# Rows of the past asked for ahead of a tile's turn, weight quarters spread, two row copies moved to GpSimd

## The chip, the cores and the metric

The kernel runs on all 8 cores of one Trainium2 chip. Each core runs the same program on its own slice. The metric is the device time in microseconds (us) of the slowest core; three timed runs before the change gave 411.38, 411.75 and 417.07, median 411.75 us.

## The reference

One block of a streaming encoder over 4096 rows of 1024 columns, in three groups of heads: gated linear attention (GLA), sliding-window attention, and cross-attention to a memory of 256 rows. What matters here is GLA: its state carries over from all earlier rows.

```python
proj = rms_norm(x, g_norm[l]) @ w_in[l]
(gq, gk, gv, gz, g_lr, sq, sk, sv, sz, xq, xz) = jnp.split(proj, split_idx, axis=-1)
log_a = jax.nn.log_sigmoid((g_lr @ w_a2[l] + b_a[l]).astype(jnp.float32)) / GLA_TAU
b = jnp.cumsum(la, axis=2)                    # la: log_a in chunks of 64 rows
k_dec = k * jnp.exp(b_end[:, :, None] - b)
u = jnp.einsum('bnshk,bnshv->bnhkv', k_dec, v)
g_end = jnp.exp(b_end)
def step(state, xs):
    g_c, u_c = xs
    return g_c[..., None] * state + u_c, state
```

The three groups' outputs go through gates, one output projection, the residual and a last RMS norm.

## The kernel before

A core owns 512 rows (4 tiles of 128). Each engine has its own hand-written program, and the engines meet in semaphores only. The order of everything below is the order in which the source calls its helpers.

**The stage of the past.** Before its own rows a core works through up to 28 tiles of earlier rows, nearest first, to know the GLA state that it starts from. `NEAR = 15` tiles are always done (the rest only if the decay leaves something, which a flag read at run time decides). This stage lies between about 10 and 155 us of the span. For tile i:

- SyncE (SP) loads 128 rows of x, 512 KB, into one of two buffers (`past_load`, L485, destination `gates`). It first waits for the squares of tile i-2 (`ss`) and for its low halves (`xlo`), which free the buffer.
- ScalarE (ACT) squares them (L857); VectorE (DVE) makes the mean (`past_mean`, L1337); GpSimd (POOL) raises it to the power -1/2 (`past_pow`, L673); ACT makes the fp16 high halves (L872), DVE the low halves (`past_low`, L1345).
- SP turns both halves with a DMA transpose from SBUF into the buffers `hT_hi` / `hT_lo` (`past_turn`, L503). It waits for `xlo` of tile i, `xhi` of tile i, and `ps` of tile i-2.
- TensorE (PE) multiplies the turned halves by the weights `w_pk` for keys and decays (`past_project` and `past_project_rest`, 24 matmuls), turns a narrow piece of the result that DVE makes (`p_lr`, L1355), multiplies that (z), and ACT and DVE make the log decays `la` from z (DVE `past_la`, L1368).
- Row 0 of `la` is then saved (L1373, `la_first`) and overwritten with the sum of all nearer decays (L1375, `nearer`), both on DVE in `past_la`. PE sums the decays with one matmul (`past_cum`, proj<-la,after). ACT takes the exponential (L900), DVE brings `nearer` up to date (L1383) and makes the decayed keys (`past_kdec`, L1410 to L1415), PE adds their products with the rows into the state (`past_sum`, 24 matmuls).

In iteration i of its loop PE does past_sum of tile i-1, z of tile i+1, then the projection of tile i+2, then past_cum of tile i+1. DVE in the same iteration goes p_lr of i+1, nearer and kdec of i, `past_low` of i+3, `la` of i+1, `past_mean` of i+4. Pieces of another job lie between these.

**The other job.** The same stage brings in the weights of the core's own projection, seven groups (KVL, SQ, GQK, XQZ, GV, GZ, SZ). Groups of 2 MB come in four quarters of 512 KB (`raw_quarters`, L475). ACT sums their magnitudes (`magnitudes`, L835) and makes their high halves (L848), DVE makes the low halves (`split_low`, L1268). A raw group may come only when its room is free. SP issues all of these DMAs in one queue, in program order: the loop `for i in range(2, NEAR)` is that order.

After the stage come the four own tiles, with PE almost without a gap to the end.

Of the kernel before, what the change touches and what calls it, by code (L numbers as in the profile page):

```python
# [34 lines left out]
NEAR = 15  # L35
# [83 lines left out]
def wait(eng, sem, value):  # L119

    if isinstance(value, int) and value <= 0:
        return
    eng.wait_ge(sem, value)


def build_kernel(nc, x, mem, pos, constants_in, w_groups, w_a2_b, w_mem, w_out, g_final, x_past, x_past_t,
                 mem_t, w_past, out):
    ctx = ExitStack()
    with ctx:
# [26 lines left out]
        la = sb("la", [P, GLA_KW])  # L156
# [310 lines left out]
        def _(sp):  # L467
# [3 lines left out]
            def raw_quarters(g, begin, end):  # L471

                n = KD * GCOLS[g] // 4
                for j in range(begin, end):
                    sp.dma_start(raw_rooms[RAW[g][0]][:, j * n:(j + 1) * n], w_groups[g][:, j * n:(j + 1) * n])\  # L475
                        .then_inc(w_raw_in[RAW[g][0]], 16)
# [14 lines left out]
            def past_turn(i):  # L491

                b, q = xT_buf(i), past
                if i > NEAR:
                    sp.wait_ge(q["ps"], i)
                elif i == NEAR:
                    sp.wait_ge(s["x_hi_s"], 1)
                    sp.wait_ge(s["x_lo_s"], 1)
                else:
                    sp.wait_ge(q["ps"], i - 1)  # L500
                sp.wait_ge(q["xhi"], i + 1)
                sp.wait_ge(q["xlo"], i + 1)
                sp.dma_start(xT_halves[b].rearrange("p a k r -> p (a k) r"), x_split[split_buf(i)].rearrange("p a d -> p (a d)"),  # L503
                             transpose=True).then_inc(xT_past_in[b], 16)
# [14 lines left out]
            raw_load(KVL)  # L519
            sp.dma_start(mem_w[:, 1], w_mem[:, 1]).then_inc(memw_in[1], 16)  # L520
            past_load(2)
            raw_quarters(SQ, 0, 1)
            past_load(3)
            raw_quarters(SQ, 1, 2)

            for i in range(2, NEAR):
                past_turn(i)
                if i + 2 < NEAR:
                    past_load(i + 2)
                if i == 2:  # L530
                    sp.wait_ge(s["halo"], HALO_PS)
                    sp.dma_start(x_in[:, 0, :], x[0:P, :]).then_inc(x_in_s[0], 16)
                    raw_quarters(SQ, 2, 3)
                if i == 3:
                    raw_quarters(SQ, 3, 4)
                if i == 4:
                    raw_quarters(GQK, 0, 2)
                if i == 5:
                    raw_quarters(GQK, 2, 3)
                if i == 6:  # L540
                    raw_quarters(GQK, 3, 4)
                if i == 7:
                    raw_quarters(GZ, 0, 1)
                if i == 8:
                    split_through(sp, KVL)
                    raw_quarters(XQZ, 0, 2)
                if i == 9:
                    raw_quarters(XQZ, 2, 4)
                if i == 10:
                    raw_quarters(GZ, 1, 2)  # L550
                if i == 11:
                    split_through(sp, SQ)
                    raw_quarters(GV, 0, 2)
                if i == 12:
                    raw_quarters(GV, 2, 4)
                if i >= 13:
                    raw_quarters(GZ, i - 11, i - 10)
            split_through(sp, XQZ)
            raw_load(SZ)
            with far_tiles_needed(sp):  # L560
# [45 lines left out]
        def _(pool):  # L606
# [55 lines left out]
            def past_pow(i):  # L662

                q, col = past, past_col(i)
                pool.wait_ge(q["mean"], i + 1)
                if i == 4:
                    pool.wait_ge(s["halo"], HALO_KV)
                    pool.wait_ge(q["krs"], 1)
                if i == 5:
                    pool.wait_ge(q["krs"], 2)  # L670
                wait(pool, q["lr"], i - 3)
                wait(pool, q["xlo"], i - 3)
                g.tensor_tensor(p_rs[:, col], p_ms[:, col], minus_half[:, 0:1], ALU.pow).then_inc(q["rs"], 1)  # L673

            def past_key_scale(i):

                q, col = past, slice(i, i + 1)
                if i == 0:
                    pool.wait_ge(s["past_top_s"], 3)
                pool.wait_ge(q["rs"], i + 1)  # L680
                g.tensor_tensor(p_krs[:, col], p_rs[:, col], past_k_scale, ALU.mult).then_inc(q["krs"], 1)

            def halo_rope():

                heads = qkv[:, 1, SWA_W:SWA_W + SWA_KVW].rearrange("p (h d) -> p h d", d=HD)
                x1, x2 = heads[:, :, 0:ROPE_HALF], heads[:, :, ROPE_HALF:2 * ROPE_HALF]
                shape = [P, SWA_KV, ROPE_HALF]
                c = cos_sin[:, HALO, 0:1, :].to_broadcast(shape)
                sn = cos_sin[:, HALO, 1:2, :].to_broadcast(shape)
                pool.wait_ge(s["cos_done"], 1)  # L690
                pool.wait_ge(s["halo"], HALO_KV)
                for i, (a, b) in enumerate(((x1, c), (x2, sn), (x2, c), (x1, sn))):
                    g.tensor_tensor(rope_t[:, i, 0:SWA_KV], a, b, ALU.mult).then_inc(s["halo"], 1)
                pool.wait_ge(s["halo"], HALO_ROPE_T)
                g.tensor_tensor(x1, rope_t[:, 0, 0:SWA_KV], rope_t[:, 1, 0:SWA_KV], ALU.subtract)\
                    .then_inc(s["halo"], 1)
                g.tensor_tensor(x2, rope_t[:, 2, 0:SWA_KV], rope_t[:, 3, 0:SWA_KV], ALU.add)\
                    .then_inc(s["halo"], 1)

            past_pow(0)  # L700
            past_key_scale(0)
            past_pow(1)
            past_key_scale(1)
            for b in range(MB):
                memory_pow(b)
            for i in range(2, NEAR):
                past_pow(i)
                if i == 4:
                    halo_rope()
            row_pow(Tile(0, 0))  # L710
            with far_tiles_needed(pool):
                for i in range(NEAR, PAST):
                    past_pow(i)

            def body(n, project, attend, first=False, last=False):
                t = n.moved(-1)
# [466 lines left out]
        def _(dve):  # L1183
# [179 lines left out]
            def past_la(i):  # L1363

                q = past
                dve.wait_ge(q["log"], 3 * (i + 1))
                wait(dve, q["sums"], i)
                v.scalar_tensor_tensor(out=la[:], in0=z_ps, scalar=0.0, in1=la_e[:], op0=ALU.min, op1=ALU.subtract)\  # L1368
                    .then_inc(q["la"], 1)

                wait(dve, q["nearer"], i)
                dve.wait_ge(q["la"], 3 * i + 1)
                v.tensor_copy(la_first, la[0:1, :]).then_inc(q["la"], 1)  # L1373
                dve.wait_ge(q["la"], 3 * i + 2)
                v.tensor_copy(la[0:1, :], nearer).then_inc(q["la"], 1)  # L1375

            def past_nearer(i):

# [138 lines left out]
            memory_keys()  # L1517
            past_mean(2)
            split_past(6, 8)
            past_la(1)  # L1520
            past_low(2)
            past_mean(3)
            past_low(3)
            group_bound(KVL)
# [955 lines left out]
```

## Time and profile before

| | |
|---|---|
| median of three timed runs | 411.75 us |
| the profiled execution | 415.35 us |
| its slowest core (7): span, first to last instruction | 413.6 us |
| spans of all cores | 406.3 to 413.6 us |
| PE busy | 372.8 us, 90% |
| DVE busy | 273.5 us, 66% |
| ACT busy | 210.3 us, 51% |
| POOL busy | 47.4 us, 11% |
| DMA moved | 51.54 MB, mean 125 GB/s |

A busy PE is not PE at its peak. The page's row of DMA shares in 40 slices reads 7 to 9 tenths (once 5) in its first 13 slices, in the stage of the past, and mostly under 3 behind slice 16; PE's row has its only values below 9, but for the last slice, among the first 15. Line numbers are those of the kernel before.

### The profile page before, as it was taken

The page shows a single profiled execution, that of the slowest core. Times are in us where ns is not written, and L with a number is a line of the kernel's source. Part 1 is how long each engine was busy: PE and PEld are TensorE (multiplying, and loading weights), DVE is VectorE, ACT ScalarE, POOL GpSimd, SP SyncE. Part 2 cuts the span into 40 slices and gives each one's busy share as a digit, 9 for nine tenths or more (in the row PEclk, how much of TensorE's full clock was granted, in tenths as well). Part 3 has the DMA queues.
Part 4 walks back from the last instruction along what each step waited for, and adds up shares of the span by engine and source line. Part 5 has one row for each costly group of instructions (what it writes and reads, how often), then busy time and mean ns, then how long its engine had stood idle before and what let it go on. Part 6 is the DMA issues. An engine that isn't in the chain of part 4 may idle for free.

```text
span 413.6 us, 7222 instructions; the slowest of 8 cores (406.3 to 413.6 us)
## 1 busy us (share of the span) xinstructions
PE 372.8 (90%) x2613; PEld 234.0 (57%) x2613; DVE 273.5 (66%) x687; ACT 210.3 (51%) x375; POOL 47.4 (11%) x114
## 2 busy tenths in 40 slices
PE   0898688899787979999999999999999999998993
PEld 0686565677565756574545566455654555455541
DVE  4689258699696796569537635673558378985532
ACT  3175468697775679472258553632252573532210
POOL 4020040020010000020020102010110110022000
PEclk9999999999999899999999999999999999999999
DMA  7995899989899550304023410000067021001102
GB/s 166 324 336 207 200 208 213 249 207 250 267 242 219 139 199 8 108 0 154 0 103 104 126 78 2 0 2 2 1 230 280 0 103 51 2 0 52 52 8 95
DMA packets 37306, 51.54 MB, mean 125 GB/s; under 512 B 28417, under 2 KB 28434, under 8 KB 35602
## 3 DMA queue, kind: packets, MB, share of 16 engines
q1 hardware_dynamic: 37266, 51.03, 44.0%
q8 instruction: 23, 0.38, 0.4%
q14 instruction: 17, 0.14, 0.1%
HBM read 42.11 MB, written 2.10 MB: 107 GB/s over the span
## 4 chain that ended last, share of the span: by engine, by line
PE 64%; issue 15%; DVE 6%; DMA 4%; ACT 1%; POOL 1%; SPq 1%; DVEq 0%; POOLq 0%; ACTq 0%
PE proj L1963 46%; PE score L1963 6%; DMA scratch<-w_group 4%; PE decay_ps L1963 3%; PE turn L1963 2%; PE kv_ps L1963 2%; PE turn L1972 1%; PE score L2205 1%; PE turn L2360 1%; DVE W L1268 1%; POOL small L673 1%; PE turn L2382 1%; DVE w_pk L1396 1%; DVE W L1725 0%; PE turn L2271 0%
## 5 line engine op out<-in xcount | busy, mean ns | idle before, releaser
L1963 PE MATMUL proj<-W,hT_hi 128*128 128x512 f16 (+1 forms) x448 | 125.7, 365 | 0.0
L1963 PE MATMUL proj<-W,hT_lo 128*128 128x512 f16 (+1 forms) x224 | 81.7, 365 | 0.0
L1963 PEld LDWEIGHTS proj<-W,hT_hi 128*128 128x128 f16 x448 | 42.4, 98 | 44.3 <-issue 2.8
L1963 PEld LDWEIGHTS proj<-W,hT_lo 128*128 128x128 f16 x224 | 21.9, 98 | 23.3
L1963 PE MATMUL proj<-w_pk,hT_hi 128*128 128x272 f16 (+1 forms) x163 | 25.2, 311 | 10.4 <-DVE w_pk L1481 10.4
L1963 PEld LDWEIGHTS proj<-w_pk,hT_hi 128*128 128x128 f16 (+1 forms) x163 | 19.2, 119 | 14.4 <-issue 10.3
L1963 PE MATMUL proj<-W 128*128 128x512 f16 x120 | 26.6, 379 | 0.0
L1268 DVE SCALAR_TENSOR_TENSOR W<-scratch,small,W 128x512 f16<-128x512 f32 (+1 forms) x40 | 26.4, 688 | 0.0
L857 ACT ACTIVATE tanh_z<-gates 128x1024 f16<-128x1024 f32 x15 | 15.8, 1051 | 16.6 <-DMA gates<-x_past 16.6
L1431 DVE SCALAR_TENSOR_TENSOR gates<-tanh_z,proj 128x512 f32<-128x512 f32 (+1 forms) x12 | 7.2, 598 | 25.5 <-ACT tanh_z L927 25.5
L673 POOL TENSOR_TENSOR small<-small 128x1 f32<-128x1 f32 x15 | 12.6, 841 | 96.9 <-DVE small L1337 96.9
L835 ACT ACTIVATE W<-scratch,small 128x1365 f32<-128x1365 f32 (+5 forms) x15 | 19.8, 1321 | 6.7 <-DMA scratch<-w_group 6.4
L927 ACT ACTIVATE tanh_z<-proj,small 128x512 f32<-128x512 f32 (+1 forms) x12 | 7.4, 617 | 30.7 <-PE proj L1963 30.6
L1963 PE MATMUL turn<-w_pk,hT_lo 128*128 128x272 f16 (+1 forms) x142 | 20.8, 301 | 0.0
L1963 PEld LDWEIGHTS proj<-W 128*128 128x128 f16 x120 | 11.5, 98 | 13.8 <-issue 0.6
L1049 ACT ACTIVATE x_halves<-W 128x512 f16<-128x512 f32 x8 | 5.0, 627 | 25.6 <-DVE W L1710 19.9
L1963 PE MATMUL proj<-W,w_pk 128*128 128x512 f32 x40 | 17.9, 597 | 0.0
L1963 PEld LDWEIGHTS turn<-w_pk,hT_lo 128*128 128x128 f16 (+1 forms) x142 | 15.7, 111 | 3.7 <-issue 0.3
L848 ACT ACTIVATE W<-scratch,small 128x512 f16<-128x512 f32 (+1 forms) x25 | 15.5, 669 | 2.8 <-DVE small L1246 2.8
L1963 PE MATMUL score<-W 128*128 128x256 f32 x64 | 14.4, 381 | 0.8 <-DVE memT_k L1329 0.8
L1963 PE MATMUL score<-gqk,W 128*128 128x256 f16 x108 | 14.2, 273 | 0.9 <-issue 0.9
L1963 PE MATMUL proj<-wa,lrT 17*128 17x256 f32 x30 | 10.3, 423 | 5.0 <-DVE la_rows L1383 5.0
(347 smaller groups left out, 761.0 us busy)
## 6 DMA issues: line engine op xcount, KB each, us to landing
gates<-x_past SPq DMA_DIRECT2D x15, 512.0 KB, 4.8
scratch<-w_group SPq DMA_DIRECT2D x12, 512.0 KB, 7.0
w_pk<-w_out SPq DMA_DIRECT2D x5, 1024.0 KB, 5.0
W<-w_group SPq DMA_DIRECT2D x8, 512.0 KB, 5.1
W<-w_out SPq DMA_DIRECT2D x2, 2048.0 KB, 8.2
W<-w_mem SPq DMA_DIRECT2D x2, 1024.0 KB, 20.5
x_in<-x SPq DMA_DIRECT2D x4, 512.0 KB, 4.9
scratch<-w_group SPq DMA_DIRECT2D x1, 2048.0 KB, 8.9
```

The costliest lines, as they stand in the source:

```text
L673: g.tensor_tensor(p_rs[:, col], p_ms[:, col], minus_half[:, 0:1], ALU.pow).then_inc(q["rs"], 1)
L835: a.activation(junk, raw_rooms[RAW[g][0]][:, begin:end], ACT.Abs, scale=g_top, accum_out=w_parts[:, g, part:part + 1]).then_inc(s["w_sum_s ...
L848: a.activation(w_hi(g)[:, k, :], raw(g)[:, k, :], ACT.Copy, scale=block_scale(g, k))\
L857: a.activation(square_junk, x_p[i % 2], ACT.Square, accum_out=p_ss[:, col]).then_inc(q["ss"], 1)
L927: a.activation(tanh_z[:, 0:width], ps[:, cols], ACT.Tanh, scale=unscale_half[:, g:g + 1])\
L1049: a.activation(y_junk[:, cols], y[t][:, cols], ACT.Square, scale=D ** -0.5, accum_out=y_ss[:, 2 * t + h:2 * t + h + 1]).then_inc(s["y_ss"], 1)
L1268: v.scalar_tensor_tensor(out=w_lo(g)[:, k, :], in0=raw(g)[:, k, :], scalar=block_scale(g, k), in1=w_hi(g)[:, k, :], op0=ALU.mult, op1=ALU. ...
L1396: v.scalar_tensor_tensor(out=halves[:, 1, :], in0=w_pk[:, k, :], scalar=past_w_scale, in1=halves[:, 0, :], op0=ALU.mult, op1=ALU.subtract) ...
L1431: v.scalar_tensor_tensor(out=gates[:, n.p, at:at + width], in0=tanh_z[:, 0:width], scalar=1.0, in1=ps[:, cols], op0=ALU.add, op1=ALU.mult) ...
L1963: return t_.matmul(o, lhsT=l, rhs=r, start=first, stop=last)
L1972: i = t_.transpose(bk[:].bitcast(F16)[:, cols], half[:, cols], ident16[:])
L2205: i = t_.transpose(mixT_banks[k // 4][:, (k % 4) * P:(k % 4 + 1) * P], mix[:, k * P:(k + 1) * P], ident[:])
```

## The change

Three things change in the stage of the past.

1. SP's order. `past_load(i + 2)` comes ahead of `past_turn(i)` in each round, not behind it. The quarters of SQ all come before the loop (two did), two of GQK too; the others follow a turn, one in most rounds, two in the rounds of XQZ and GV.
2. The two row copies of each tile go from DVE to POOL (`past_rows`). POOL's order puts the rows of tile i+1 ahead of `past_pow(i + 4)`. DVE's next `past_la` waits for the copies of the tile before.
3. On DVE `past_low(2)` goes ahead of `past_la(1)`.

```diff
             past_load(2)
-            raw_quarters(SQ, 0, 1)
+            raw_quarters(SQ, 0, 4)
             past_load(3)
-            raw_quarters(SQ, 1, 2)
+            raw_quarters(GQK, 0, 2)
             for i in range(2, NEAR):
-                past_turn(i)
                 if i + 2 < NEAR:
                     past_load(i + 2)
-                if i == 2:
+                past_turn(i)
+                if i in (3, 4):
+                    raw_quarters(GQK, i - 1, i)
+                if i in (5, 7):
+                    raw_quarters(GZ, i // 2 - 2, i // 2 - 1)
+                if i == 6:
                     sp.wait_ge(s["halo"], HALO_PS)
                     sp.dma_start(x_in[:, 0, :], x[0:P, :]).then_inc(x_in_s[0], 16)
...
                 if i == 8:
                     split_through(sp, KVL)
-                    raw_quarters(XQZ, 0, 2)
...
+                if i in (8, 9):
+                    raw_quarters(XQZ, 2 * i - 16, 2 * i - 14)
                 if i == 11:
                     split_through(sp, SQ)
-                    raw_quarters(GV, 0, 2)
...
+                if i in (11, 12):
+                    raw_quarters(GV, 2 * i - 22, 2 * i - 20)
+            raw_quarters(GZ, 2, 4)
             split_through(sp, XQZ)
             raw_load(SZ)
...
+            def past_rows(i):
+
+                q = past
+                wait(pool, q["nearer"], i)
+                pool.wait_ge(q["la"], 3 * i + 1)
+                g.tensor_copy(la_first, la[0:1, :]).then_inc(q["la"], 1)
+                pool.wait_ge(q["la"], 3 * i + 2)
+                g.tensor_copy(la[0:1, :], nearer).then_inc(q["la"], 1)
...
                 wait(dve, q["sums"], i)
+                wait(dve, q["la"], 3 * i)
                 v.scalar_tensor_tensor(out=la[:], in0=z_ps, scalar=0.0, in1=la_e[:], op0=ALU.min, op1=ALU.subtract)\
                     .then_inc(q["la"], 1)
-                wait(dve, q["nearer"], i)
-                dve.wait_ge(q["la"], 3 * i + 1)
-                v.tensor_copy(la_first, la[0:1, :]).then_inc(q["la"], 1)
-                dve.wait_ge(q["la"], 3 * i + 2)
-                v.tensor_copy(la[0:1, :], nearer).then_inc(q["la"], 1)
...
             split_past(6, 8)
+            past_low(2)
             past_la(1)
-            past_low(2)
```

SP's queue in the rounds 6 to 8 of the loop, before. `gates<-x_past` is `past_load`, DMA_TRANSPOSE is `past_turn` (of tiles 6, 7 and 8 here), `<-w_group` are raw quarters.

```order
L503 DMA_TRANSPOSE hT_hi<-x_halves 128x16x128 [waits past_xlo,past_xhi,past_ps]
L485 DMA gates<-x_past 128x1024 [waits past_xlo,past_ss]
L475 DMA W<-w_group 128x1024
L503 DMA_TRANSPOSE hT_lo<-W 128x16x128 [waits past_xlo,past_xhi,past_ps]
L485 DMA gates<-x_past 128x1024 [waits past_xlo,past_ss]
L475 DMA W<-w_group 128x1024
L503 DMA_TRANSPOSE hT_hi<-W 128x16x128 [waits past_xlo,past_xhi,past_ps]
L485 DMA gates<-x_past 128x1024 [waits past_xlo,past_ss]
```

The same rounds in the changed kernel:

```order
L485 DMA gates<-x_past 128x1024 [waits past_xlo,past_ss]
L503 DMA_TRANSPOSE hT_hi<-x_halves 128x16x128 [waits past_xlo,past_xhi,past_ps]
L536 DMA x_in<-x 128x1024 [waits halo]
L485 DMA gates<-x_past 128x1024 [waits past_xlo,past_ss]
L503 DMA_TRANSPOSE hT_lo<-W 128x16x128 [waits past_xlo,past_xhi,past_ps]
L475 DMA W<-w_group 128x1024
L485 DMA gates<-x_past 128x1024 [waits past_xlo,past_ss]
L503 DMA_TRANSPOSE hT_hi<-W 128x16x128 [waits past_xlo,past_xhi,past_ps]
```

Each load now stands directly ahead of a transpose instead of directly behind one.

SP's queue at the start of the stage in the changed kernel, from the load of tile 2 to the turn of tile 3; before, one quarter stood behind each of the first two loads, and one behind the load of tile 4.

```order
L485 DMA gates<-x_past 128x1024 [waits past_xlo,past_ss]
L475 DMA scratch<-w_group 128x1024 x4
L485 DMA gates<-x_past 128x1024 [waits past_xlo,past_ss]
L475 DMA W<-w_group 128x1024 x2
L485 DMA gates<-x_past 128x1024 [waits past_xlo,past_ss]
L503 DMA_TRANSPOSE hT_hi<-W 128x16x128 [waits past_xlo,past_xhi,past_ps]
L485 DMA gates<-x_past 128x1024 [waits past_xlo,past_ss]
L503 DMA_TRANSPOSE hT_lo<-W 128x16x128 [waits past_xlo,past_xhi,past_ps]
```

Six quarters are queued ahead of the first turn instead of two.

POOL in the changed kernel, where the loop of the stage begins: L661 is `past_pow`, the COPY pair is `past_rows`. Before, the powers stood there alone.

```order
L661 TENSOR_TENSOR small<-small 128x1 [waits past_lr,past_krs,past_xlo,halo,past_mean]
L676 COPY la_rows<-la 1x256 [waits past_la,past_nearer]
L678 COPY la<-la_rows 1x256 [waits past_la]
L661 TENSOR_TENSOR small<-small 128x1 [waits past_lr,past_xlo,past_krs,past_mean]
L676 COPY la_rows<-la 1x256 [waits past_la,past_nearer]
L678 COPY la<-la_rows 1x256 [waits past_la]
L661 TENSOR_TENSOR small<-small 128x1 [waits past_xlo,past_lr,past_mean]
```

Every power now stands behind the two copies of a tile, which wait for DVE's `la`.

## Rows read from the trace of the kernel before

**Rows 1.** Span of the slowest core: us from first to last instruction, mean granted clock.
```profile
core 7: 413.6 us, clock 0.994
```
**Rows 2.** Timeline of PE, core 7: start, us, instructions, idle before and releaser.
```profile
46.03 0.52 PE L1963 MATMUL proj<-gv,hT_hi 128*128 128x272 f16 x3 [1.77 <-DMA hT_hi<-W]
...
51.90 0.28 PE L2071 MATMUL turn<-ident,p_lr 128*16 128x128 f32 x1 [1.72 <-DVE p_lr L1355]
...
134.71 0.67 PE L1963 MATMUL proj<-wa,lrT 17*128 17x256 f32 x2 [2.71 <-DVE la_rows L1383]
...
144.31 0.51 PE L1963 MATMUL proj<-gv,hT_hi 128*128 128x272 f16 x3
...
153.80 0.70 PE L1963 MATMUL proj<-la,after 128*128 128x256 f32 x2 [2.54 <-DVE la L1375]
```
**Rows 3.** Timeline of PE in undisturbed tiles: decay sums, projection of tile 8.
```profile
90.36 0.59 PE L1963 MATMUL proj<-la,after 128*128 128x256 f32 x2
...
94.25 0.51 PE L1963 MATMUL proj<-gv,hT_hi 128*128 128x272 f16 x3
...
97.14 0.59 PE L1963 MATMUL proj<-la,after 128*128 128x256 f32 x2
```
**Rows 4.** Timeline of SP's queue: start, time at issue, instruction.
```profile
83.63 0.80 SPq L485 DMA_DIRECT2D gates<-x_past  x1
...
88.09 2.03 SPq L503 DMA_TRANSPOSE hT_hi<-W  x1
...
98.88 0.89 SPq L475 DMA_DIRECT2D scratch<-w_group  x2
101.89 5.13 SPq L503 DMA_TRANSPOSE hT_hi<-x_in  x1
...
136.96 1.88 SPq L503 DMA_TRANSPOSE hT_hi<-W  x1
```
**Rows 5.** DMA issues at 83.6, 137, 98.1, 98.9, 43.6, 189: KB each, us to landing.
```profile
gates<-x_past SPq DMA_DIRECT2D x1, 512.0 KB, 4.5
...
hT_hi<-W SPq DMA_TRANSPOSE x1, 4.3
...
gates<-x_past SPq DMA_DIRECT2D x1, 512.0 KB, 6.1
...
scratch<-w_group SPq DMA_DIRECT2D x2, 512.0 KB, 7.5
...
gates<-x_past SPq DMA_DIRECT2D x1, 512.0 KB, 6.7
...
x_in<-x SPq DMA_DIRECT2D x1, 512.0 KB, 3.6
```
**Rows 6.** Timeline of ACT where it waits for a load and for a raw group.
```profile
50.31 1.06 ACT L857 ACTIVATE tanh_z<-gates 128x1024 f16<-128x1024 f32 x1 [4.48 <-DMA gates<-x_past]
...
132.25 1.43 ACT L835 ACTIVATE W<-scratch,small 128x1365 f32<-128x1365 f32 x1 [3.96 <-DMA scratch<-w_group]
```
**Rows 7.** Busy time of engines, granted clock, DMA share and GB/s in three stretches.
```profile
26.00:38.00 12.00, 10.77 (x48) 8.13 (x47) 10.64 (x33) 6.87 (x14) 2.56 (x5) 1.00 0.90 306
38.00:42.00 4.00, 4.00 (x21) 3.51 (x20) 3.04 (x7) 3.32 (x7) 0.55 (x1) 1.00 0.06 22
...
136.00:138.00 2.00, 2.00 (x10) 1.32 (x9) 1.93 (x3) 1.94 (x5) 0.00 (x0) 0.50 0.02 6
```
**Rows 8.** Timeline of DVE: log decays, splits, low halves of tile 10.
```profile
88.59 0.42 DVE L1368 SCALAR_TENSOR_TENSOR la<-proj,la_e 128x256 f32<-128x256 f32 x1
...
89.70 1.39 DVE L1268 SCALAR_TENSOR_TENSOR W<-scratch,small,W 128x512 f16<-128x512 f32 x2
...
100.53 1.28 DVE L1345 SCALAR_TENSOR_TENSOR x_in<-gates,small,x_in 128x1024 f16<-128x1024 f32 x1
```
**Rows 9.** Timeline of POOL: a cast of 128 columns, and a power beside DVE's splits.
```profile
4.82 0.29 POOL L635 CAST ident<-ident 128x128 f16<-128x128 f32 x1
...
89.85 1.66 POOL L673 TENSOR_TENSOR small<-small 128x1 f32<-128x1 f32 x1 [5.19 <-DVE small L1337]
```

More of the change, by code:

```diff
@@ L521, in _ @@
             past_load(2)
-            raw_quarters(SQ, 0, 1)
+            raw_quarters(SQ, 0, 4)
             past_load(3)
-            raw_quarters(SQ, 1, 2)
+            raw_quarters(GQK, 0, 2)
             for i in range(2, NEAR):
-                past_turn(i)
                 if i + 2 < NEAR:
                     past_load(i + 2)
-                if i == 2:
+                past_turn(i)
[4 more added lines that the diff above has]
+                if i == 6:
                     sp.wait_ge(s["halo"], HALO_PS)
                     sp.dma_start(x_in[:, 0, :], x[0:P, :]).then_inc(x_in_s[0], 16)
[L533 to L543, printed above, removed]
                 if i == 8:
                     split_through(sp, KVL)
-                    raw_quarters(XQZ, 0, 2)
[L547 to L550, printed above, removed]
+                if i in (8, 9):
+                    raw_quarters(XQZ, 2 * i - 16, 2 * i - 14)
                 if i == 11:
                     split_through(sp, SQ)
-                    raw_quarters(GV, 0, 2)
[L554 to L557, printed above, removed]
+                if i in (11, 12):
+                    raw_quarters(GV, 2 * i - 22, 2 * i - 20)
+            raw_quarters(GZ, 2, 4)
             split_through(sp, XQZ)
@@ L701, in _ @@
             past_key_scale(0)
+            past_rows(0)
             past_pow(1)
@@ L705, in _ @@
                 memory_pow(b)
-            for i in range(2, NEAR):
-                past_pow(i)
-                if i == 4:
+            past_pow(2)
+            past_rows(1)
+            past_pow(3)
+            past_pow(4)
+            for i in range(1, NEAR - 1):
+                past_rows(i + 1)
+                if i + 4 < NEAR:
+                    past_pow(i + 4)
+                if i == 2:
                     halo_rope()
-            row_pow(Tile(0, 0))
+                if i == NEAR - 3:
+                    row_pow(Tile(0, 0))
             with far_tiles_needed(pool):
@@ L713, in _ @@
                     past_pow(i)
+                    past_rows(i)
             def body(n, project, attend, first=False, last=False):
```

## The prediction

> **What bounds the kernel now.** I read the spans of the cores first, to know which one decides: core 7, at nearly full clock [rows 1]. Then the page's slices: PE is full from slice 16 on and the change touches nothing there, so whatever it does, it does before about 155 us. There I read PE's timeline. The projection of tile 2 starts at 46.03, that of tile 14 at 144.31 [rows 2]: 98.3 us for 12 tiles, 8.19 each. Undisturbed, one tile takes PE 97.14 - 90.36 = 6.8 us, without a gap [rows 3]. So of the 98.3 us 81 are PE's own and 17 are waits and their after-effects.
>
> The waits are of two kinds. PE waits for p_lr, and behind it stands a load: ACT squares tile 4 only at 50.31, having idled 4.48 us for `gates<-x_past`, and DVE's mean, which stands ahead of p_lr in its program, waits with it [rows 2, 6]. And PE waits for a decay behind which a raw group stands: ACT idled 3.96 us for GV at 132.25, and PE stood 2.71 us before 134.71 [rows 2, 6]. Behind that gap the granted clock is 0.50 in 136 to 138, the lower of the two levels [rows 7], which makes that tile longer still.
>
> The third view is SP's queue, and it shows what matters most for this change. The transpose issued at 136.96 holds the queue 1.88 us, with nothing else in flight, and lands 4.3 us after its start; the one at 88.09, where the load of 83.63 had landed (4.5 us), holds it 2.03. The transpose at 101.89 holds it 5.13 us, to 107.02. The last two DMAs ahead of it are the quarters from 98.88 on, and they land 7.5 us after their issues, the second at about 106.9 [rows 4, 5]. **A transpose is held at the head of SP's queue until all DMAs issued ahead of it have landed**, and lands 4.3 - 1.9 = 2.4 us after its issue ends.
>
> **The change, part by part.** *Load ahead of turn.* Both wait for the same thing, the low halves of tile i (`xlo`). Call that moment T. Before, with an empty queue, the turn lands at T + 4.3 and the load about T + 2.1 + 4.5 = T + 6.6. Now the load goes at T and lands at T + 0.1 + 4.5; the turn is held until then and lands at T + 7.0. The load gains some 2 us in each tile, which ends the waits of the first kind; the turn loses 2.7. What is late next is the turn. It has little room: tile 8's T is 88.09, when its transpose could be issued [rows 4], and its projection starts at 94.25 [rows 3], 6.2 later. So the turn is 0.8 us late even in an undisturbed tile.
>
> That makes a loop over two tiles: projection of tile i, 97.14 - 94.25 = 2.9 us [rows 3]; from its end to T of tile i+2, whose low halves start at 100.53 and take 1.28, 101.8 - 97.14 = 4.7 [rows 3, 8]; load 0.1 + 4.5; turn 2.4. Sum 14.6, or 7.3 us per tile. Bounds of the load: 3.6, the row of a load with nothing beside it, and 6.7, the load of tile 4 with a turn in flight and two more behind [rows 5]. I take 4.5, as in most tiles one quarter or none is beside it.
>
> *Quarters.* In the four rounds that follow two quarters (XQZ, GV) I take the load that has two quarters with it, 6.1 [rows 5]: 16.2, or 8.1 per tile. Eight tiles of 7.3 and four of 8.1 are 90.8 us. GV's last quarters are again issued shortly before ACT wants them; the wait there costs between 0 and the 3.96 of now [rows 6], I take 1.5.
>
> *The start.* In 26 to 38 the DMA moves 306 GB/s at a share of 0.90 [rows 7], so some 340 when full. Four more quarters (2.1 MB) and one load (0.5 MB) now have to land before the first turn is let go. The DMAs of before have landed by about 39 (the share in 38 to 42 is 0.06 [rows 7]); 2.6 MB at 340 GB/s are 7.7 us more, less the 1.2 us in which the DMA was idle in 26 to 38: 45.5. The turn lands at 47.9, 1.9 us later than the 46.03 of now [rows 2]. Moving `past_low(2)` ahead and the copies away makes DVE 1 to 1.6 us earlier here, but this is hidden behind the queue, and worth nothing. The gap of PE grows from 1.8 to 3.7; if the clock falls to 0.50 behind it, that costs 1 to 2 us, which I leave to the range.
>
> *Copies on POOL.* DVE is rid of 15 pairs. One pair is 89.70 - 89.01 = 0.7 us from the end of `la` to DVE's next long instruction [rows 8]. In the undisturbed tile DVE is busy throughout, but PE is as well, so I give this nothing. In return the copies take POOL at least 0.3 each (the cast of 128 columns took 0.29) and at most 1.66 (the power beside two splits) [rows 9]: 0.6 to 3.3 for the pair, I take 1.6. They are wanted when the projection ends: 90.36 - 89.01 = 1.35 us behind `la` [rows 3, 8], and with 7.3 us per tile 0.6 later, at 1.95. So they are hidden, barely. Queued behind them is the power of tile i+4, then ACT's high halves and DVE's low halves; that chain gets about 1 us later and has the longer tile to lie in. Only for tile 14 is there no cover: PE already waits 2.54 us for the second copy at 153.80 [rows 2], and gets 0.6 more.
>
> **Sum.** 47.9 + 90.8 + 1.5 = 140.2 for the start of tile 14's projection, against 144.3: -4.1. With +0.6 at the last copy -3.5. Behind it nothing changes. The profiled execution took 415.35 us with a span of 413.6; they would be 411.85 and 410.1. It stands 3.6 us above the median of the timed runs, so against that median: 411.75 - 3.5 = **408.3 us** (rounded).
>
> **The rivals.** *Much faster: the turn isn't late.* With loads at 3.6 us the loop is 13.7, 6.85 per tile: 47.9 + 82.2 + 1.5 = 131.6, less 144.3, plus 0.6, is -12.1: 399.7 us. For it: the load is now alone in the queue in half of the rounds. Against: all eight cores load at once in this stage, and loads with one quarter took 4.5. Chance 0.16, and half of it near 404, where only some rounds are like this. The Trainium skill (DMA: Bandwidth & Descriptors, Rules for kernel authors) says that a transpose next to ordinary DMAs needs nothing. Taken as a rule of time too, the turn would land 4.3 us after its issue, tiles would go at PE's 6.8, and the sum would be below 400; the 5.13 us of the transpose at 101.89 [rows 4] speak against it, so I add no chance for it.
>
> *Slower: the load in front of the turn is slow.* If loads take 6.7 us, as the one of tile 4 did [rows 5], the loop is 2.9 + 4.7 + 0.1 + 6.7 + 2.4 = 16.8, 8.4 per tile: 47.9 + 100.8 + 1.5 = 150.2, +5.9, with the last copy +6.5: 418.3 us. It decides from (144.3 - 47.9 - 1.5 - 0.6) / 12 = 7.86 us per tile, a loop of 15.7, that is a mean landing of 5.6 us. For it: before, a slow load hurt only what lay behind it by slack; now it delays the turn one for one, and the slowest core counts. Chance 0.17.
>
> *GpSimd's copies are in the way.* If a pair takes 2.55 us, it comes 0.6 late for PE in each of 12 tiles, +7.2: 415.5. For it: the power at 89.85 took 1.66 beside DVE's splits [rows 9]. The Trainium skill (SBUF: State Buffer, Who interferes with whom) says that a DVE instruction with two SBUF inputs and a GpSimd instruction that reads SBUF exclude each other for a whole instruction. By that rule both copies could stand behind a split. Against: of the splits only one or two follow `la`, at 0.7 each, and the first copy may start ahead of them. Chance 0.1.
>
> *The change moves waits without gain.* p_lr is no longer waited for, but the same time is waited at the turn: 411.8 us. Chance 0.15, beside 0.42 for the forecast.
>
> **Numbers.** Range 403 to 416: it leaves out half of the first rival and the upper parts of the second and third. Two per cent are 8.2 us, about what a measurement of this kernel tells from no change. Faster by more needs the first rival nearly whole, 0.13; slower by more needs the second or third beyond their price, 0.08; within it 0.79.
>
> **What would show it.** PE's waits for p_lr gone, and waits of 0.5 to 1 us for `hT_hi` / `hT_lo` in most tiles instead; transposes that hold SP's queue 4 to 5 us everywhere, none at 2; the first projection of tile 2 at about 48; 7.3 us per tile in rounds 4 to 9; the pair on POOL at 1 to 2 us. Wrong would be: transposes issued in 2 us with a load in flight, tiles at 6.8, or PE waiting for `la` in every tile.

## The result, and the profile after

The changed kernel takes 1.0215 times as long as the kernel before, 95% interval [1.0112, 1.0319]. Its six executions took 419.52 (the profiled one), 421.85, 423.55, 424.70, 432.44 and 433.67 us; beside them the kernel before had a median of 412.76. So it became slower. Forecast were 408.3 and a range up to 416. In many executions of these chips, the last two here among them, some cores ran at a granted clock near 0.92, whatever the kernel; ratios leave such executions out, and where the text says **mean span**, it is the mean over all cores with a granted clock above 0.955 in the timed executions of the kernels compared on one chip.

Spans of the fastest core and of the slowest, for [rows 1]:
```profile
core 0: 413.7 us, clock 0.983
...
core 2: 417.8 us, clock 0.974
```
All cores are longer now: before they lay between 406.3 and 413.6, now between 413.7 and 417.8.

PE's timeline of core 2, for [rows 2, 3]:
```profile
49.69 0.86 PE L1965 MATMUL proj<-gv,hT_hi 128*128 128x272 f16 x3 [5.81 <-DMA hT_hi<-W]
...
66.02 0.52 PE L1965 MATMUL proj<-gv,hT_hi 128*128 128x272 f16 x3 [0.37 <-DMA hT_hi<-W]
...
87.89 0.52 PE L1965 MATMUL turn<-gv,hT_lo 128*128 128x272 f16 x3 [0.55 <-DMA hT_lo<-W]
94.98 0.52 PE L1965 MATMUL proj<-gv,hT_hi 128*128 128x272 f16 x3 [0.24 <-DMA hT_hi<-W]
103.51 0.52 PE L1965 MATMUL turn<-gv,hT_lo 128*128 128x272 f16 x3 [1.58 <-DMA hT_lo<-W]
...
112.50 1.18 PE L1965 MATMUL proj<-wa,lrT 17*128 17x256 f32 x2 [3.53 <-DVE la_rows L1385]
...
141.86 0.70 PE L1965 MATMUL proj<-la,after 128*128 128x256 f32 x2 [0.74 <-POOL la L678]
145.85 0.51 PE L1965 MATMUL proj<-gv,hT_hi 128*128 128x272 f16 x3
...
156.45 0.87 PE L1965 MATMUL proj<-la,after 128*128 128x256 f32 x2 [3.65 <-POOL la L678]
```
Tile 2's projection starts at 49.69, tile 14's at 145.85: 96.2 us for 12 tiles. PE's waits for `p_lr` are gone on this core (on five of the eight a single one, of 1.1 to 1.2 us, is left between 115 and 121); in their place stand a first wait of 5.81 for the turn, small waits for turns, and waits for GpSimd's copy.

SP's queue, for [rows 4]:
```profile
40.11 0.33 SPq L485 DMA_DIRECT2D gates<-x_past  x1
40.55 6.94 SPq L503 DMA_TRANSPOSE hT_hi<-W  x1
...
87.69 0.33 SPq L485 DMA_DIRECT2D gates<-x_past  x1
88.12 4.39 SPq L503 DMA_TRANSPOSE hT_hi<-W  x1
...
101.59 1.05 SPq L475 DMA_DIRECT2D scratch<-w_group  x2
102.74 0.38 SPq L485 DMA_DIRECT2D gates<-x_past  x1
103.22 7.94 SPq L503 DMA_TRANSPOSE hT_hi<-x_in  x1
...
139.11 1.82 SPq L503 DMA_TRANSPOSE hT_hi<-W  x1
```
And the times to landing of the loads issued at 40.11, 87.69 and 102.74, and of the turn issued at 103.22, for [rows 5]:
```profile
gates<-x_past SPq DMA_DIRECT2D x1, 512.0 KB, 7.6
...
gates<-x_past SPq DMA_DIRECT2D x1, 512.0 KB, 5.0
...
gates<-x_past SPq DMA_DIRECT2D x1, 512.0 KB, 8.6
...
hT_hi<-x_in SPq DMA_TRANSPOSE x1, 10.0
```
The hold fits to 0.1 us: 102.74 + 8.6 = 111.3, and the turn's issue ends at 103.22 + 7.94 = 111.2. With nothing ahead of it (139.11) the same transpose takes 1.82.

ACT's wait for a raw group, for [rows 6], and engines, clock and DMA in four stretches, for [rows 7]:
```profile
110.06 1.43 ACT L841 ACTIVATE W<-scratch,small 128x1365 f32<-128x1365 f32 x1 [6.52 <-DMA scratch<-w_group]
```
```profile
38.00:42.00 4.00, 4.00 (x21) 3.51 (x20) 2.07 (x3) 0.99 (x2) 0.78 (x2) 1.00 1.04 344
...
50.00:52.00 2.00, 2.00 (x11) 1.32 (x10) 0.00 (x0) 0.42 (x2) 0.00 (x0) 0.50 0.78 268
...
116.00:118.00 2.00, 2.00 (x10) 1.36 (x9) 1.66 (x4) 1.73 (x4) 1.60 (x3) 0.50 0.93 241
...
158.00:160.00 2.00, 2.00 (x16) 1.69 (x15) 1.18 (x3) 1.80 (x3) 0.00 (x0) 0.50 0.05 16
```
In 38 to 42, where the DMA was idle before (22 GB/s [rows 7]), it now moves 344 GB/s. At 110.06 ACT waits 6.52 us for XQZ's last quarters: the turn of 95.52 held the queue 6.02 us, so they were issued at 101.59, where core 7 issued them at 98.88 before [rows 4]. The clock falls to 0.50 (1.2 of 2.4 GHz) in the last three stretches shown, at the gaps of 5.81, 3.53 and 3.65 us above; on the core shown ahead of the prediction there was one. At the start of tile 2 (46 to 51 us) all eight cores are at 0.50 for a while now, before only core 0 was.

GpSimd's copies, for [rows 9]: the first pair of the stage, one copy alone, and the last pair; then what DVE does beside the first pair and the last.
```profile
22.03 1.32 POOL L676 COPY la_rows<-la 1x256 f32<-1x256 f32 x1 [0.87 <-DVE la L1375]
23.41 1.28 POOL L678 COPY la<-la_rows 1x256 f32<-1x256 f32 x1
...
147.16 0.39 POOL L676 COPY la_rows<-la 1x256 f32<-1x256 f32 x1 [5.36 <-DVE la L1375]
...
154.81 0.78 POOL L676 COPY la_rows<-la 1x256 f32<-1x256 f32 x1 [5.85 <-DVE la L1375]
155.65 0.74 POOL L678 COPY la<-la_rows 1x256 f32<-1x256 f32 x1
```
```profile
21.88 1.22 DVE L1504 SCALAR_TENSOR_TENSOR x_in<-hT_hi,small 128x1024 f32<-128x1024 f32 x1
23.02 1.42 DVE L1351 SCALAR_TENSOR_TENSOR x_in<-gates,small,x_in 128x1024 f16<-128x1024 f32 x1
...
154.60 1.54 DVE L1274 SCALAR_TENSOR_TENSOR W<-scratch,small,W 128x512 f16<-128x512 f32 x2
```
The copy of 22.03 ends at 23.35, 0.25 us behind the end of DVE's instruction of 21.88; that of 23.41 ends at 24.69, 0.25 behind the end of the one of 23.02. All 96 copies of the eight cores that took more than 0.42 us started while a SCALAR_TENSOR_TENSOR of DVE ran, and ended 0.25 to 0.26 us behind it; the other 144 took 0.39.

Since single cores differ, I averaged over the cores of a profiled execution whose clock was above 0.955 (eight before and after): start of tile 2's projection, start-to-start time of each tile, and end of the stage (start of `turn<-ident,x_halves`):
```
tile            start   2     3    4    5    6    7    8    9    10   11   12   13   14    end
before           45.6  9.3   8.5  7.8  8.3  6.7  6.9  7.1  8.9  8.6  6.8  8.3  7.3  10.3  150.2
after            48.6  8.8   7.7  7.3  8.0  7.1  7.4  8.3  9.0  8.6  7.2  8.3  7.8  11.4  155.4
first round      47.5  8.1   7.0  7.9  7.9  7.0  6.9  7.0  8.7  8.6  6.8  8.5  7.3  10.2  149.3
later rounds     45.4 10.8   8.9  7.2  8.1  7.1  7.0  8.9  9.0  8.5  7.5  8.2  7.2  10.2  154.0
quarters only    47.2  8.0   6.7  7.2  7.0  6.7  6.7  6.9  9.4  8.3  6.8  8.2  7.3  10.2  146.7
quarters+copies  48.3  8.5   6.7  7.4  7.4  7.2  7.3  7.1  9.2  8.4  6.9  8.7  7.8  11.5  152.4
```
(The last four are experiments below.) After against before: start +3.0; tiles 2 to 5 -2.0; tiles 6 to 8 +2.0; 9 to 13 +1.0; tile 14 +1.2: the stage ends 5.2 us later, and the mean of the eight spans grew from 410.4 to 415.7. Behind the stage nothing moved: span less end is 260.2 us in the mean before and 260.4 after. The profiled execution was a short one of its kind: the mean span over all six executions of the changed kernel is 417.4, and in the repeat on the third chip below the start is 49.5, the 12 tiles take 99.1 and the stage ends at 160.1 (five cores). The table says where the time goes, and less than all of how much.

### The profile page after: what moved, and what is told of

Its sections match the earlier page's. It is cut to its first block, busy times and chain, and to the rows that moved or that the text cites. A ratio compares the mean times of both kernels' runs of the same rounds, so it can differ in the third digit from the quotient of the medians.

```text
span 417.8 us, 7222 instructions; the slowest of 8 cores (413.7 to 417.8 us)
## 1 busy us (share of the span) xinstructions
PE 378.0 (90%) x2613; PEld 237.8 (57%) x2613; DVE 267.5 (64%) x657; ACT 210.2 (50%) x375; POOL 60.4 (14%) x144
## 4 chain that ended last, share of the span: by engine, by line
PE 65%; DMA 16%; issue 6%; DVE 6%; SPq 3%; ACT 2%; POOL 1%; DVEq 0%; POOLq 0%; ACTq 0%
PE proj L1965 48%; PE score L1965 7%; DMA hT_hi<-W 5%; DMA W<-mem 5%; DMA scratch<-w_group 3%; PE decay_ps L1965 3%; PE kv_ps L1965 2%; DMA hT_lo<-W 2%; DMA hT_hi<-x_halves 2%; SPq L503 1%; PE turn L1974 1%; PE turn L1965 1%; PE turn L2362 1%; PE score L2207 1%; PE turn L2384 1%
## 5 line engine op out<-in xcount | busy, mean ns | idle before, releaser
L1965 PE MATMUL proj<-w_pk,hT_hi 128*128 128x272 f16 (+1 forms) x163 | 27.4, 330 | 10.2 <-DVE w_pk L1483 10.2
L1965 PEld LDWEIGHTS proj<-w_pk,hT_hi 128*128 128x128 f16 (+1 forms) x163 | 20.2, 125 | 15.9 <-issue 10.4
L676 POOL COPY la_rows<-la 1x256 f32<-1x256 f32 x15 | 8.9, 592 | 80.9 <-DVE la L1375 80.9
L1965 PEld LDWEIGHTS proj<-W 128*128 128x128 f16 x120 | 11.5, 98 | 13.8 <-issue 0.6
L736 POOL TENSOR_TENSOR rope_t<-qkv,cs 128x80 f32<-128x80 f32 x16 | 5.1, 354 | 71.4 <-DVE qkv L1425 41.0
```

The source lines that it names most:

```text
L676: g.tensor_copy(la_first, la[0:1, :]).then_inc(q["la"], 1)
L736: g.tensor_tensor(rope_t[:, i], a, b, ALU.mult).then_inc(s["rope_steps"], 1)
L1965: return t_.matmul(o, lhsT=l, rhs=r, start=first, stop=last)
```

## The experiments

Mean spans in us, chip by chip (standard error over the cores 0.3 to 0.8 us, and 1.0 for act_quarters and act_both; act_both rests on 9 cores):
```
first chip    before 408.1  copies_only 409.6  queue_only 413.3  load_ahead_only 414.9  quarters_only 407.9
second chip   before 409.6  after_turn_first 414.2  act_loads 414.5  act_quarters 421.1  act_both 431.9
third chip    before 409.8  after_again 420.5  after_copies_back 416.5  quarters_copies 413.1  quarters_same_chip 409.8
fourth chip   before 408.3  ahead_first_round 408.7  ahead_later_rounds 414.6  copies_but_last 409.0  quarters_after_first_turn 409.4
```

**The parts alone.** `load_ahead_only`, on the kernel before:
```
+                if i + 2 < NEAR:
+                    past_load(i + 2)
                 past_turn(i)
-                if i + 2 < NEAR:
-                    past_load(i + 2)
```


> The kernel before with only the load asked for ahead of the turn in each round; quarters stay in the rounds of before. Theory A (the hold by the load in front is the cost): turns hold the queue 4 to 5 us in each round, tiles take 7.2 us where they took 6.8, waits for p_lr are gone, no long gap at the start; 0 to +4 us. Theory B (the quarters' new places are the cost): within 1 us of before or faster by up to 4, since the waits for p_lr go.

`quarters_only` has the changed kernel's places of `raw_quarters` and `x_in`, with turn ahead of load as before:
```
-            raw_quarters(SQ, 0, 1)
+            raw_quarters(SQ, 0, 4)
             past_load(3)
-            raw_quarters(SQ, 1, 2)
+            raw_quarters(GQK, 0, 2)
...
                 past_turn(i)
                 if i + 2 < NEAR:
                     past_load(i + 2)
+                if i in (3, 4):
+                    raw_quarters(GQK, i - 1, i)
```


> The kernel before with only the quarters where the change has them (six ahead of the first turn, then one or two a round); turns stay ahead of loads. Theory A (the load in front of the turn is the cost): near before, -3 to +1 us, the start 2 to 3 us late and made up by shorter waits behind. Theory B (six quarters ahead of the first turn are the cost): +4 us or more, with PE idle over 4 us before tile 2 and a stretch at the half clock behind it.

`queue_only` has both of these, `copies_only` the moved copies alone:
```
+            def past_rows(i):
+                g.tensor_copy(la_first, la[0:1, :]).then_inc(q["la"], 1)
...
+                g.tensor_copy(la[0:1, :], nearer).then_inc(q["la"], 1)
...
-                v.tensor_copy(la_first, la[0:1, :]).then_inc(q["la"], 1)
-                v.tensor_copy(la[0:1, :], nearer).then_inc(q["la"], 1)
```


> The kernel before with SP's order of the changed kernel alone (loads ahead of turns, quarters where the change has them), copies on VectorE. Theory (the queue is what costs): most of the change's loss is here, +5 to +9 us against before; the turn of tile 2 lands near 50, XQZ's quarters hold the turns of tiles 9 and 10 for 6 to 8 us, two of the three stretches at the half clock are there. Rival (the copies cost): within 2 us of before.

> The kernel before with one part of the change alone: the two row copies of each tile go to GpSimd, SP's queue is as before, past_low(2) stays behind past_la(1). Theory (the queue is what costs): a pair of copies takes 0.8 to 1.3 us on GpSimd and is hidden in most tiles; at the last tile PE waits some 1 us longer, and that may bring one more stretch at the half clock; in all 0 to +2.5 us against before. Rival (the copies cost): +5 us or more, with PE waiting for `la` in several tiles.

Measured, as mean spans against 408.1: load ahead +6.8, the queue as a whole +5.2, quarters -0.2, copies +1.5. Medians of whole executions were 423.89, 429.57, 424.39 and 423.89 against 424.7. The load ahead cost more than the +4 that its theory allowed. So nothing in the change makes the kernel faster, and the load ahead is most of its price.

**The change less one part.** `after_turn_first` is the changed kernel with turn and load in their old order, `after_copies_back` the changed kernel with the copies on DVE again (and `past_low(2)` ahead of `past_la(1)`, as changed), `quarters_copies` the kernel before with quarters and copies, and two are repeats for one chip (`after_again` and, of quarters_only, `quarters_same_chip`):
```
+                past_turn(i)
                 if i + 2 < NEAR:
                     past_load(i + 2)
-                past_turn(i)
```


> The changed kernel with one line moved back: past_turn(i) ahead of past_load(i + 2) in each round; quarters and copies stay as changed. Theory (the load in front of the turn is the cost): 5 to 8 us faster than the changed kernel, within +1 to +3 us of before; turns issue in about 2 us where nothing but an old quarter is in flight, and tiles in the undisturbed rounds take 6.7 to 6.9 us again. Rival (copies and quarters together cost): within 2 us of the changed kernel.

> The changed kernel itself, on one chip with the three that follow, so that each part can be taken off it there. All theories: 4 to 10 us above before.

> The changed kernel with the two row copies back on VectorE; SP's queue and the swap of past_low(2) as changed. Theory (two costs that add: about 6 us from loads ahead of turns, 2 to 3 from the copies): 2 to 3 us faster than the changed kernel. Rival (the queue is all): within 1 us of it.

> The kernel before with the quarters where the change has them and the copies on GpSimd; turns ahead of loads, past_low(2) behind past_la(1). Theory (two costs): 4 to 7 us faster than the changed kernel, since the load in front of the turn is gone, and 2 to 4 us above the kernel with the quarters alone. Rival (quarters and copies together cost what the load in front does): within 2 us of the changed kernel.

> The kernel before with only the quarters moved, on this chip. Theory: within 2 us of before, rather faster than slower; the start 2 us later, PE's waits for p_lr shorter by 3 us or more. It is also the candidate to beat before. Rival (six quarters ahead of the first turn cost): 3 us or more above before.

On the second chip the turn first leaves +4.6, more than the +1 to +3 expected (ratio 1.0185 [0.9911, 1.0460], which alone decides nothing). On the third all four corners are there, as mean spans against 409.8: quarters 0.0, with copies +3.3, with load ahead +6.7, with both +10.7. 3.3 + 6.7 = 10.0: within their errors the two costs add. The swap of `past_low(2)` was never run alone; the queue has it in the +6.7 here and lacks it in the +5.2 of `queue_only`, on another chip, so it gains nothing that these runs can tell.

**Where the load ahead costs.** `ahead_first_round` has it for i = 2 alone, `ahead_later_rounds` for all i but 2:
```
+                if i == 2 and i + 2 < NEAR:
+                    past_load(i + 2)
                 past_turn(i)
-                if i + 2 < NEAR:
+                if not (i == 2) and i + 2 < NEAR:
                     past_load(i + 2)
```


> The kernel before with one edit: only in the first round (i = 2) is the load, that of tile 4, asked for ahead of the turn; all later rounds keep turn, then load. Theory S (what the load ahead costs, it costs at the start: the first transpose is held until everything that fills SP's queue at the start has landed, so tile 2 starts late on every core): tile 2's projection starts 1 to 2 us later than in the kernel before, the spans grow by 2 to 4 us. Rival L (it costs in the loop, one transpose after the other): no change here beyond 1 us.

> The kernel before with the load ahead of the turn in all rounds but the first (i = 3 to 12). Theory S: the start is that of the kernel before, the spans are within 2 us of it. Rival L: the spans grow by 4 to 7 us as with the load ahead in every round, and the time from tile 2's projection to tile 14's is 3 us or more longer than before. If both this and the one with the first round alone grow by 3 or so, the cost is shared.

First round alone: ratio 1.0011 [0.9958, 1.0064], mean span +0.4. Later rounds: 1.0134 [1.0048, 1.0220], mean span +6.3. So I had the wrong theory: the first turn does start tile 2 at 47.5 instead of 45.6, but tiles 2 and 3 then take 8.1 and 7.0 instead of 9.3 and 8.5, because tile 4's rows are there; what is late at the start is paid back. It is the loop that loses. SP's queue of ahead_later_rounds, core 7, and what PE waits for:
```profile
45.55 0.97 SPq L485 DMA_DIRECT2D gates<-x_past  x1
46.62 7.58 SPq L503 DMA_TRANSPOSE hT_lo<-W  x1
```
```profile
56.71 0.52 PE L1965 MATMUL turn<-gv,hT_lo 128*128 128x272 f16 x3 [1.64 <-DMA hT_lo<-W]
...
105.40 0.84 PE L1965 MATMUL turn<-gv,hT_lo 128*128 128x272 f16 x3 [3.35 <-DMA hT_lo<-W]
```
Against before, by the table: tile 3's turn is late (tile 2 takes 10.8 instead of 9.3), tile 9's too, held by XQZ's quarters and the load (tile 8: 8.9 instead of 7.1), and on every core at least one of the projections of tiles 4 to 6 waits for a turn, for 0.5 to 3.1 us.

**The copies.** `copies_but_last` leaves tile 14's pair on DVE:
```
+                if i < NEAR - 2:
+                    past_rows(i + 1)
```


> The kernel before with the pair of row copies on GpSimd for tiles 0 to 13, and tile 14's pair left to DVE. With all pairs on GpSimd the cost was 1 to 4 us in earlier runs. Theory E (the cost is the last pair, for which PE waits without cover): the wait ahead of tile 14's rank projection is again 2.5 us as in the kernel before, instead of 3.1 to 3.7, and the spans are within 1 us of before. Rival T (PE waits for the pair in many tiles): spans 2 to 3 us longer than before, with waits for GpSimd's `la` of 0.3 to 0.8 us in the tiles between.

Ratio 1.0035 [0.9985, 1.0086], mean span +0.7. Tile 14's decay sum in copies_only and in copies_but_last, both core 4:
```profile
144.31 0.70 PE L1977 MATMUL proj<-la,after 128*128 128x256 f32 x2 [3.64 <-POOL la L690]
```
```profile
150.57 0.70 PE L1984 MATMUL proj<-la,after 128*128 128x256 f32 x2 [2.63 <-DVE la L1395]
```
That is 1.0 us for the last pair, and nearly all of what copies_only loses beyond copies_but_last (1.5 and 0.7, on two chips). But on the third chip the copies cost 3.3 to 4.0. The table shows where: without the load ahead and with the quarters moved, tiles 5 to 7 go at PE's pace (7.0, 6.7, 6.7), with the copies on GpSimd they take 7.4, 7.2, 7.3. DVE, GpSimd and PE in quarters_copies, core 6:
```profile
84.22 0.42 DVE L1375 SCALAR_TENSOR_TENSOR la<-proj,la_e 128x256 f32<-128x256 f32 x1
...
85.08 1.54 DVE L1274 SCALAR_TENSOR_TENSOR W<-scratch,small,W 128x512 f16<-128x512 f32 x2
```
```profile
84.77 0.39 POOL L676 COPY la_rows<-la 1x256 f32<-1x256 f32 x1 [4.65 <-DVE la L1375]
85.22 0.86 POOL L678 COPY la<-la_rows 1x256 f32<-1x256 f32 x1
```
```profile
86.13 0.70 PE L1965 MATMUL proj<-la,after 128*128 128x256 f32 x2
```
and in quarters_only, core 6, DVE and PE:
```profile
82.04 0.42 DVE L1356 SCALAR_TENSOR_TENSOR la<-proj,la_e 128x256 f32<-128x256 f32 x1
82.56 0.28 DVE L1361 COPY la_rows<-la 1x256 f32<-1x256 f32 x1
82.87 0.28 DVE L1363 COPY la<-la_rows 1x256 f32<-1x256 f32 x1
```
```profile
83.81 0.59 PE L1951 MATMUL proj<-la,after 128*128 128x256 f32 x2
```
On DVE the pair is done at 83.15, 1.1 us behind the start of `la`, and PE comes 0.66 us later, when it has finished its projection. On GpSimd it is done at 86.08, 1.86 behind, and PE starts at 86.13: the copy lets it go, 1.91 behind `la` instead of 1.77 (in the kernel before it was 1.77 too, 90.36 - 88.59 [rows 3, 8]). The late start and the longer pair of matmuls (0.70 for 0.59) are 0.25 us a tile; tiles 5 to 7 are 0.4 to 0.6 longer, and where the rest goes isn't shown. Nor is it shown why the copies cost 1.5 without the quarters moved and 3.3 with them, on two chips.

**Another queue.** If the hold is the queue's, the loads or the quarters could go by ACT's queue. `act_loads` (loads from tile 6 on), `act_quarters` (quarters from round 4 on) and `act_both`, on the kernel before, in ACT's program behind `past_square`:
```
                 if i + 4 < NEAR:
                     past_square(i + 4)
+                if i + 5 < NEAR:
+                    past_load(i + 5)
```


> The kernel before with the loads of tiles 6 to 14 issued by ScalarE, behind its square of the tile before, in place of SP; everything else as before. It asks whether a DMA in another engine's queue holds a turn. Theory A (a turn is held by whatever DMA of the core is in flight): turns whose start falls on a load in flight are held as before, time within 2 us of before. Theory B (only SP's own queue holds it): turns issue in about 2 us wherever no quarter of SP's is in flight, a load in flight or not; loads land 1 us earlier in most tiles; -1 to -5 us against before, unless ScalarE's issue time of 0.4 to 0.8 us a load is in the way.

> The kernel before with the weight quarters of rounds 4 to 14 issued by ScalarE and not by SP; loads and turns stay with SP. Theory A (any DMA in flight holds a turn): the turns of tiles 9, 10, 12 and 13 are held 3 to 5 us as before, time within 2 us of before. Theory B (only SP's own queue): each turn issues when SP's load has landed, about 2 us in nearly all rounds; -2 to -6 us against before, if ScalarE's issues (0.4 to 0.9 us a quarter) don't cost it.

> Both: loads and quarters of rounds 4 to 14 issued by ScalarE, SP's queue holds only the turns there. Theory A (any DMA in flight holds a turn): turns of 3 to 7 us as before, within 2 us of before or slower by ScalarE's issues. Theory B (only SP's own queue): every turn from tile 5 on issues in about 2 us and lands 4.3 us after its start; -3 to -8 us against before; if so a candidate that beats both kernels.

Mean spans +4.9, +11.5 and +22.3; the ratio is 1.0186 [1.0003, 1.0369] for act_loads. All three are slower, act_loads and act_quarters by more than the 2 us that theory A allowed them. Two turns of act_loads, core 4, the loads that ACT issues beside them, and the times to landing of the load of 69.68 and of the turn of 84.66:
```profile
69.68 4.23 SPq L503 DMA_TRANSPOSE hT_hi<-x_halves  x1
...
84.66 1.77 SPq L503 DMA_TRANSPOSE hT_hi<-W  x1
```
```profile
69.68 0.33 ACTq L805 DMA_DIRECT2D gates<-x_past  x1
...
84.96 0.34 ACTq L805 DMA_DIRECT2D gates<-x_past  x1
```
```profile
gates<-x_past ACTq DMA_DIRECT2D x1, 512.0 KB, 4.4
...
hT_hi<-W SPq DMA_TRANSPOSE x1, 6.1
```
At 69.68 the last of SP's own DMAs, a quarter of 65.82, lands by 70.1, but the turn is held to 73.91; ACT's load, issued in the same moment, lands at 74.1. Eight turns of act_loads are like this, with ACT's load alone in flight beyond the first 1.5 us, and are held 4.1 to 4.6 us, to within 0.2 us of that load's landing. At 84.66 ACT's load goes out 0.3 us behind the turn, and the turn is issued in 1.77. So theory A holds: **a turn is held by what ACT's queue has in flight too**, if that went out ahead of it or in the same moment. (In act_quarters and act_both some such turns are let go up to 1.5 us ahead of that landing; why isn't shown.) What goes out behind the turn doesn't hold it, but makes it land later: after 6.1 us there. In act_quarters, core 4, ACT issues two quarters 0.7 us behind a turn:
```profile
87.27 1.76 SPq L503 DMA_TRANSPOSE hT_hi<-W  x1
```
```profile
87.99 0.83 ACTq L789 DMA_DIRECT2D scratch<-w_group  x2
```
```profile
hT_hi<-W SPq DMA_TRANSPOSE x1, 9.6
```
It lands after 9.6 us; with nothing beside it 4.3 were enough [rows 5]. The Trainium skill (DMA: Bandwidth & Descriptors, Rules for kernel authors) says that DMAs spread over the issuing engines run on the same 16 DMA engines, and that nothing but issue time is saved. The trace agrees: 9.6 for 4.3. How the +4.9 to +22.3 divide between holds, later landings and ACT's own issues and waits isn't shown.

**A version meant to beat both.** `quarters_after_first_turn`: before's start of the queue, and after it the quarters spread:
```
                 if i == 2:
+                    raw_quarters(SQ, 2, 4)
+                if i == 3:
+                    raw_quarters(GQK, 0, 2)
+                if i in (4, 5):
+                    raw_quarters(GQK, i - 2, i - 1)
+                if i == 6:
                     sp.wait_ge(s["halo"], HALO_PS)
```


> A version meant to beat both: turns ahead of loads as before, row copies on DVE as before, the start of the queue as before (two quarters of SQ ahead of the first turn), and the other quarters at most one or two a round from there on, close to the places that the change gives them. If the quarters' places are worth something once the first turn isn't held by them: tile 2's projection starts at 45 to 46 us, PE's waits for p_lr are 1 to 3 us in all, and the spans are 2 to 4 us shorter than before. If they are worth nothing: spans as before, within 1 us.

Mean span +1.1, one undisturbed execution of 415.05 against a median of 415.8. It gains nothing; the places of the quarters are worth nothing in either form. (The profiled execution of quarters_only ended its stage 3.5 us earlier than that of before, by the table; in the mean over all executions, on two chips, nothing of it is left. What takes it back there, no trace shows.)

## Why the prediction was wrong

*The hold: right.* Every turn waits for all DMAs ahead of it. With a DMA ahead, the turns of core 2 land 5.0 to 7.9 us behind the start of their issue, two after 9.1 and 10.0; T + 7.0 was forecast. The sign named for it, 4 to 5 us of issue everywhere and none at 2, was too narrow: they are 3.2 to 7.9, and 1.82 for tile 14, which has nothing in flight ahead of it.

*The loop over two tiles: right where it was worked out.* 7.3 us a tile were forecast for rounds without two quarters: 66.02 to 94.98 are four tiles of 7.24. (I named rounds 4 to 9 for it; 8 and 9, with XQZ's quarters, took 8.5 and 11.4 on core 2.) That is core 2; in the mean of the cores tiles 3 to 7 took 7.5. PE's waits for `p_lr` went, as forecast, but for the one that five cores kept.

*The comparison of the loop with before: the step that failed.* I set 90.8 us for 12 tiles, plus 1.5, against the 98.3 of core 7, the slowest core of one execution. The mean core of that execution took 94.4; core 7's other 4 us were waits in tiles 4, 9, 12 and 13, by its timeline of PE. They are chance as far as the runs tell: in other executions of the kernel before core 7's span lay between 403.1 and 417.8 us, and the slowest core was mostly another. Against the mean core the same sum gives -2.1 for the loop, not -6.0. Measured are +1.0 (95.4 us). This one step is 3.9 of the 8.7 us between the -3.5 forecast and the +5.2 of the table; the loop's own length is 3.0, the start 1.1 (0.4 of it again core 7 against the mean), and the last copy 0.6.

*The rounds with GV and XQZ, and the first: undersized.* Of the 3.0 us of the loop's length, 1.5 are tile 2 (8.8 for 7.3), which runs in part at half clock behind its longer gap, some 1.0 are tiles 3 to 7 (7.5 for 7.3), and the rest, under 1, the tiles from 8 on with the rounds of two quarters. On the slowest core those rounds cost more. The load of 102.74 took 8.6 us, where I had taken 6.1 for all such rounds, and ACT waited 6.52 for XQZ, where I had said that it would not wait beyond the 8.1 us per tile. I priced what the load in front does to the turn, but not what the held turn does to the quarters queued behind it. GV's wait was 1.90 at 134.41, forecast 1.5.

*The start: right in kind, 47.9 forecast, 48.6 in the mean and 49.69 on the slowest core.* The 1 to 2 us for the clock, left to the range, were real: tile 2 ran in part at 0.50 on all eight cores. On the slowest core two more such stretches followed.

*The copies: the size right, the cover wrong.* From tile 1 on the pair takes 0.8 to 1.6 us (tile 0's took 2.66), 1.6 was forecast. I called it hidden, since tiles would be 0.6 us longer; where they are, it is, nearly; where a tile runs at PE's pace, the 1.35 us behind the end of `la` don't suffice. For the last pair I had +0.6; it is +1.0 to +1.2. In all +3.3 to +4.0 beside the rest of the change. The Trainium skill (SBUF: State Buffer, Who interferes with whom) has DVE's two-input instructions and GpSimd's reads exclude each other for a whole instruction. The trace agrees: a copy that starts while such an instruction of DVE runs ends 0.25 us behind it, 96 times of 96. Beside a split of some 0.7 us that makes 0.74 to 0.90 of the 0.39, and beside DVE's 1.22 and 1.42 us at the start of the stage 1.32 and 1.28. So how long a copy takes depends on where in the split it starts; the rival's 2.55 for a pair came true, but for tile 0's alone (2.66).

*Which rival came true.* "The load in front of the turn is slow" gave 418.3, deciding from 7.86 us per tile; the slowest core took 8.01. Its time was the nearest, its mechanism only half: the ten loads of the loop landed in 5.2 us in the mean, less than the 5.6 that it wanted, and much of the rest came from the first tile, the clock and the copies. That its time came near is in part luck. It had 0.17, and the range held no case in which the start, the clock, the quarters and the copies all cost a little.

## What to carry to other kernels

Compare a forecast for a pipelined stage with the mean core of before, tile by tile, and not with the slowest core: that one's chance waits are not removed by the change, they move to another core. A transfer put ahead of another in a queue that holds its head costs the one behind it and all that is queued behind that; it pays only where the first is what the stage waits for in most tiles, and here 4 of 12 tiles (2 to 5) became shorter, by 2.0 us in all. And an instruction moved to an idle engine is free only if the time to its consumer is longer there in the fastest tiles too, not in the average one.

## What was unexpected of the hardware

A transpose is held by DMAs of another engine's queue as by its own: 4.23 us of issue beside a load that ACT issued in the same moment, 1.77 where that load went out 0.3 us later. And one that goes out at once is not faster for it: 1.76 us of issue, and 9.6 to land, beside two quarters issued behind it.

An engine's copy of one row of 256 elements costs 0.28 us on DVE and 0.39 on GpSimd alone. If a DVE instruction with two inputs is running when it starts, it ends 0.25 us behind that instruction, whatever that one's length: up to 1.32 us here. The other way round DVE pays: the pair of splits beside GpSimd's copy took 1.54 instead of 1.39 us.
